# Head parity on the partition halves, and a 64-column solve, in the first mixer

### What is the reference?

```
def attn_rwkv_mixer(x, w_in, ..., w_out, layer_idx):
    p = x @ w_in
    ya = diff_attention_group(p[..., :A_COLS], ...)
    yb = rwkv7_group(p[..., A_COLS:], ...)
    return jnp.concatenate([ya, yb], axis=-1) @ w_out

def step(state, inp):                       # in rwkv7_scan, per head, over 256 tokens
    r_t, d_t, k_t, v_t, kk_t, a_t = inp
    sa = jnp.einsum('bhvk,bhk->bhv', state, -kk_t)
    state = state * d_t[:, :, None, :] + sa[..., None] * (kk_t * a_t)[:, :, None, :] + v_t[..., None] * k_t[:, :, None, :]
    return state, jnp.einsum('bhvk,bhk->bhv', state, r_t)

y = (y - mu) * lax.rsqrt(var + B_LNX_EPS) * hp(lnx_g) + hp(lnx_b)   # rwkv7_group, after the scan
y = y + jnp.sum(r * k * hp(r_k), -1, keepdims=True) * v
return (y.reshape(bn, s, B_WIDTH) * g).astype(pb.dtype)
```

### What does the change do?

The recurrence's operands are laid out with even heads on partitions 0 to 63 and odd heads on 64 to 127, and token chunks in the free dimension. The solve takes M1's compact form with 4 units (of 64 columns, two partition halves) in a batch instead of 4 of 128. Turns into token order are products with an identity or with a diagonal of chunk decays. The state is one tile of 4x64 columns; its decay is applied by ScalarE. The weight splits that GpSimd made in M0 go to VectorE, and GpSimd makes the solve's masks and gating products between them. Attention is scaled and turned before the solve; its half of the product with w_out (16 of 32 products) is made there and kept, and added to x during the solve; after the recurrence the other 16 are made. Rows of w_out are taken in another order. The table of constants loses the 128-column masks. The diff, cut to its core:

```diff
-            for u in range(M0_UNITS):
-                if u not in LOW_BY_VECTOR:
-                    split_low(pool, nc.gpsimd, "M0", u)
...
+            def beside_masks(lv):
+                if lv == 1:
+                    step(TTg(rk, mixT[:, 0:4, :], N[4], ALU.mult), "rk_half")
+                elif lv == 2:
+                    step(TTg(rk, rk, spread(cols[:, 30:34], 2, [P, 4, SEQ]), ALU.mult), "rk_ready")
+                elif lv == 3:
+                    pool.wait_ge(S["scalar_step"], STEP["v_copied"])
+                    step(TTg(bonus_v, V16, g_tm, ALU.mult), "value_gated")
+                elif lv == 4:
+                    step(TTg(bias_g.rearrange(by_chunk, c=NC), g_tm.rearrange(by_chunk, c=NC), spread(lnxb, 1, [P, NC, 4, CS]), ALU.mult), "bias_gated")
+                elif lv == 5:
+                    step(TTg(g_tm.rearrange(by_chunk, c=NC), g_tm.rearrange(by_chunk, c=NC), spread(lnxg, 1, [P, NC, 4, CS]), ALU.mult), "gain_gated")
+            solve_pool(pool, 0, at_, beside_masks)
 
             pool.wait_ge(S["scalar_step"], STEP["bonus_ready"])
-            step(TTg(bonus_v.rearrange("p t (h c) -> p t h c", h=8), V_tm.rearrange("p t (h c) -> p t h c", h=8),
-                     spread(bonus, 3, [P, TT, 8, 64]), ALU.mult), "bonus_v")
-            step(TTg(bonus_v, bonus_v, spread(lnxb, 1, [P, TT, 512]), ALU.add), "bonus_v_bias")
-            step(TTg(bonus_v, bonus_v, g_tm, ALU.mult), "bonus_v_gated")
-            step(TTg(g_tm, g_tm, spread(lnxg, 1, [P, TT, 512]), ALU.mult), "gain_gated")
+            step(TTg(bonus_v, bonus_v, spread(bonus, 2, [P, 16, CS]), ALU.mult), "bonus_v")
+            step(TTg(bonus_v, bonus_v, bias_g, ALU.add), "bonus_out")
...
+        def units(s):
+            return 4 if s < SOLVE1 else 8
+        def batch(s, t, b):
+            n = units(s)
+            return t[:, n * b:n * b + n, 0:CS]
...
         def products(s, bank, b, left, right):
 
-            if s < SOLVE1:
-                for u in range(4):
-                    last = nc.tensor.matmul(ps[:, bank, u * P:(u + 1) * P], left[:, 4 * b + u, :],
-                                            ident if right is None else right[:, 4 * b + u, :], start=True, stop=True)
-                return last
...
+            def by_head(bank, left, right, start=True, stop=True):
+                for t in range(4):
+                    for par in range(2):
+                        last = mm(ps[half(par), bank[0], bank[1] + t * CS:bank[1] + (t + 1) * CS], left(t)[half(par)], right(t)[half(par)],
+                                  start=start and (stop or t == 0), stop=stop, skip_group_check=True)
+                return last
...
+            pe.wait_ge(S["attn_ready"], 3)
+            pe.wait_ge(S["decay_exp"], 4)
+            for tt in range(TT):
+                for h in range(4):
+                    last = nc.tensor.transpose(ps[:, 4 + tt, h * P:(h + 1) * P], y_tok[:, tt, h * P:(h + 1) * P], ident)
+                last.then_inc(S["outs_turned"], 1)
+            def project_out(h, tt, kts):
+                for kt in kts:
+                    last = mm(ps[:, 2 * tt + h, :], xT[:, kt, tt * P:(tt + 1) * P], wv(base + 7 + h, CH)[:, kt, :],
+                              start=(kt == kts[0]), stop=(kt == kts[-1]))
+                return last
+            pe.wait_ge(S["outsT_ready"], 2)
+            pe.wait_ge(S["scalar_step"], STEP["v_copied"])
+            for h in range(2):
+                pe.wait_ge(*w_load(base + 7 + h))
+                for tt in range(TT):
+                    project_out(h, tt, range(0, 4)).then_inc(S["attended"], 1)
+            pe.wait_ge(S["vector_step"], STEP["beta_ready"])
+            pe.wait_ge(S["decay_exp"], 8)
+            for i, src in enumerate((betaT, gammaT)):
+                if i:
+                    pe.wait_ge(S["vector_step"], STEP["factors_ready"])
+                for c in range(NC):
+                    if i:
+                        pe.wait_ge(S["part_out"], 4)
+                    for t in range(4):
+                        for par in range(2):
+                            last = mm(ps[half(par), 4 - 4 * i + c, t * P:(t + 1) * P], src[half(par), t, tokens(c)], KR[half(par), t, :, tokens(c)],
+                                      start=True, stop=True)
                     last.then_inc(S["pairs_done"], 1)
 
+            pe.wait_ge(S["pairs_out"], 2)
+            turn_rows(KR[:, :, 0, :], 4, lambda c, t: one)
             pe.wait_ge(S["pairs_out"], 4)
-            for tt in range(TT):
-                for h in range(8):
-                    last = mm(ps[:, tt, h * 64:(h + 1) * 64], bt_[:, tt * 8 + unit0(h), 0:P], V_tm[:, tt, h * 64:(h + 1) * 64],
-                              start=True, stop=True)
+            pe.wait_ge(S["vector_step"], STEP["lam_rows"])
+            turn_rows(betaT, 6, lambda c, t: lam_rows[:, c, t, :])
+            def beside_solve():
+                pe.wait_ge(S["tm_out"], 1)
+                turn_rows(gammaT, 4, lambda c, t: lam_rows[:, c, t, :])
+                pe.wait_ge(S["pairs_out"], 8)
+                pe.wait_ge(S["tm_out"], 2)
+                for c in range(NC):
+                    last = by_head((6 + c // 2, (c % 2) * 256), lambda t: bt_[:, 4 * c + t, 0:CS], lambda t: V_tm[:, c, t, :])
+                last.then_inc(S["tensor_step"], 1)
+            pe.wait_ge(S["pairs_out"], 8)
+            solve_pe(pe, 0, beside_solve)
...
+                y = (6 + c % 2, 0)
+                if c:
+                    pe.wait_ge(S["state_ready"], c)
+                    if c == 1:
+                        pe.wait_ge(S["scalar_step"], STEP["xk_ready"])
+                    by_head((4, 0), lambda t: XKT[:, c, t, :], lambda t: Sp[:, t, :]).then_inc(S["u_done"], 1)
+                    if c >= 2:
+                        pe.wait_ge(S["y_out"], c - 1)
+                    by_head(y, lambda t: KR[:, t, 1, tokens(c)], lambda t: Sp[:, t, :], stop=False)
+                by_head(y, lambda t: bt_[:, 4 * c + t, CS:P], lambda t: V_tm[:, c, t, :], start=(c == 0), stop=False)
+                if c < 3:
+                    by_head((5, 0), lambda t: gamma_tm[:, c, t, :], lambda t: V_tm[:, c, t, :], stop=False)
 
                 pe.wait_ge(S["u_ready"], c + 1)
-                if c == 0:
-
-                    pe.wait_ge(S["scalar_step"], STEP["bonus_ready"])
                 if c < 3:
-                    rows = slice(r0, r0 + 64)
-                    for h in range(8):
-                        p0 = 64 * (h % 2)
-                        o = ps[p0:p0 + 64, 5, (h // 2) * 64:(h // 2 + 1) * 64]
-                        hc = slice(h * 64, (h + 1) * 64)
-                        mm(o, gamma_tm[rows, tt, hc], V_tm[rows, tt, hc], start=True, stop=False)
-                        last = mm(o, beta_tm[rows, tt, hc], U_[rows, tt, hc], start=False, stop=True)
-                    last.then_inc(S["incr_done"], 1)
-                for h in range(8):
-                    last = mm(ps[r0:r0 + 64, 6 + tt, h * 64:(h + 1) * 64], at_[:, tt * 8 + unit0(h), P + r0:P + r0 + 64],
-                              U_[:, tt, h * 64:(h + 1) * 64], start=False, stop=(h == 7), skip_group_check=True)
-                last.then_inc(S["y_done"], 1)
+                    by_head((5, 0), lambda t: beta_tm[:, c, t, :], lambda t: U_[:, c, t, :], start=False).then_inc(S["incr_done"], 1)
+                by_head(y, lambda t: at_[:, 4 * c + t, CS:P], lambda t: U_[:, c, t, :], start=False).then_inc(S["y_done"], 1)
...
+                for c in (2 * tt, 2 * tt + 1):
+                    last = by_head((2 + tt, (c % 2) * 256), lambda t: Yr[:, 4 * c + t, :], lambda t: one)
+                last.then_inc(S["outs_turned"], 1)
+            for tt in range(TT):
+                turn_outs(tt)
+                pe.wait_ge(S["outsT_ready"], 2 + tt + 1)
+                for h in range(2):
+                    last = project_out(h, tt, range(4, 8))
+                    if tt:
+                        last.then_inc(S["wide_used"], 1)
+                    elif h:
...
+            for i in range(4):
+                h, tt = divmod(i, 2)
+                act.wait_ge(S["attended"], 3 + i)
+                nc.scalar.copy(partial[:, tt, h * 512:(h + 1) * 512], ps[:, 2 * tt + h, :]).then_inc(S["part_out"], 1)
...
+            for c in (1, 2):
+                act.wait_ge(S["state_ready"], c)
+                for t in range(4):
+                    last = nc.scalar.mul(S_scaled[:, t, :], Sp[:, t, :], lamC[:, t, c:c + 1])
+                last.then_inc(S["state_scaled"], 1)
...
-            for u in LOW_BY_VECTOR:
+                if n in (4, 8):
+                    tt = n // 4 - 1
+                    dve.wait_ge(S["part_out"], 4)
+                    link(stt(out=x_tok[:, tt, :], in0=x_tok[:, tt, :], scalar=ALPHA, in1=partial[:, tt, :], op0=ALU.mult, op1=ALU.add))
+            for u in range(6):
...
+            split_low(dve, v, "M0", 6)
             softmax_a(1)
+            split_low(dve, v, "M0", 7)
             softmax_b(1)
```

(15 more changed lines are left out.)

### What does the profiler show before the change?

One profiled execution on the slowest core, in us unless ns is written; L12 is line 12 of the kernel. 1 busy time (PEld: TensorE's weight loads), 2 busy tenths in 40 slices (PEclk: granted clock), 3 DMA queues, 4 the chain that ended last, 5 costly groups with the idle time before them and its releaser, 6 DMA issues.

```text
span 1789.9 us, 28008 instructions
## 1 busy us (share of the span) xinstructions
PE 1619.2 (90%) x11384; PEld 1037.1 (58%) x11384; DVE 748.5 (42%) x1106; ACT 411.1 (23%) x614; POOL 167.6 (9%) x102
## 2 busy tenths in 40 slices
PE   6866977899999999998888999856999999999996
PEld 6865973644444454543887899745745454545442
DVE  2687553422222232223786554554523232222224
ACT  3342221111111111112444632552011111111111
POOL 2434420000000000000200052112000000000000
PEclk9996998799999999999799999978899999999998
DMA  9310006489999999999242100405499999999993
GB/s 336 110 45 0 1 1 247 159 318 407 418 410 413 408 419 413 411 413 375 100 142 95 48 3 5 189 1 216 190 388 412 410 414 415 413 413 414 412 412 139
DMA packets 102701, 471.56 MB, mean 263 GB/s; under 512 B 10064, under 2 KB 11232, under 8 KB 69216
## 3 DMA queue, kind: packets, MB, share of 16 engines
q1 hardware_dynamic: 100480, 463.66, 65.0%
q0 software_dynamic: 2144, 6.78, 1.1%
HBM read 469.35 MB, written 1.05 MB: 263 GB/s over the span
## 4 chain that ended last, share of the span: by engine, by line
PE 81%; DVE 12%; ACT 4%; DMA 2%; issue 1%; POOL 0%; SPq 0%; DVEq 0%; ACTq 0%; POOLq 0%
PE ps L1941 25%; PE ps L1961 13%; PE ps L338 8%; PE ps L1912 7%; PE ps L1985 7%; PE ps L505 3%; PE ps L500 3%; PE ps L1386 3%; PE ps L2055 2%; PE ps L785 2%; PE ps L1953 2%; DMA wide_ring<-in_l_w_in 1%; PE ps L2047 1%; PE ps L1924 1%; DMA arena<-in_l_router_b 1%
## 5 line engine op out<-in xcount | busy, mean ns | idle before, releaser
L1941 PE MATMUL ps<-wide_ring,arena 128*64 128x512 f32 x2048 | 453.6, 595 | 0.0
L1941 PEld LDWEIGHTS ps<-wide_ring,arena 128*64 128x64 f32 x2048 | 141.4, 137 | 265.0 <-issue 261.1
L1961 PE MATMUL ps<-narrow_ring,arena 128*64 128x512 f32 x1024 | 239.3, 598 | 0.0
L338 PE MATMUL ps<-xT_high,w_parts 128*128 128x256 f32 x1120 | 216.7, 293 | 20.6 <-ACT w_parts L314 13.2
L338 PEld LDWEIGHTS ps<-xT_high,w_parts 128*128 128x128 f32 x1120 | 183.3, 199 | 23.4 <-issue 11.3
L2257 DVE TENSOR_TENSOR y_parts<-ps,y_parts 128x512 fp32r<-128x512 f32 x128 | 88.2, 689 | 196.5 <-ACT y_parts L2129 196.5
L2125 ACT ACTIVATE arena<-ps 128x256 f32<-128x256 f32 x64 | 24.7, 386 | 563.4 <-PE ps L1941 563.4
L1912 PEld LDWEIGHTS ps<-one_hots,h_parts 128*128 128x128 f32 x1024 | 132.0, 189 | 34.0 <-issue 24.3
L1985 PE MATMUL ps<-y_parts,one_hots_turned 128*128 128x512 f32 x512 | 146.0, 406 | 0.8 <-DVE y_parts L2257 0.8
L1961 PEld LDWEIGHTS ps<-narrow_ring,arena 128*64 128x64 f32 x1024 | 67.8, 136 | 132.8 <-issue 132.1
L1912 PE MATMUL ps<-one_hots,h_parts 128*128 128x256 f32 x1024 | 140.1, 285 | 2.9 <-DVE one_hots L2225 2.9
(11 more groups left out here) (362 smaller groups left out, 1847.8 us busy)
## 6 DMA issues: line engine op xcount, KB each, us to landing
wide_ring<-in_l_exp_gate SPq DMA_DIRECT2D x128, 1024.0 KB, 9.6
wide_ring<-in_l_exp_up SPq DMA_DIRECT2D x256, 512.0 KB, 11.1
narrow_ring<-in_l_exp_down SPq DMA_DIRECT2D x128, 1024.0 KB, 16.0
wide_ring<-in_l_w_in SPq DMA_DIRECT2D x37, 512.0 KB, 5.1
wide_ring<-in_l_w_in SPq DMA_DIRECT2D x18, 1024.0 KB, 8.8
wide_ring<-in_l_w_out SPq DMA_DIRECT2D x12, 512.0 KB, 5.0
wide_ring<-in_l_w_out SPq DMA_DIRECT2D x6, 1024.0 KB, 8.1
wide_ring<-in_l_sh_gate SPq DMA_DIRECT2D x2, 1024.0 KB, 4.9
```

The lines of the kernel that those rows point to most:

```text
L338: last = nc.tensor.matmul(ps[:, u % 4, half * 256:(half + 1) * 256], lhsT, rhs, start=(n == 0), stop=(n == 3 * KT - 1))
L1941: last = mm(ps[64 * e:64 * e + 64, 4 + p, :], hTe[:, p, kt, 64 * e:64 * e + 64], gu_view((wide0 + 2 * p + e) % RING, kt), start=(kt == 0), ...
L1961: last = mm(ps[64 * e:64 * e + 64, 6 + h, :], turned[:, p, j * P + 64 * e:j * P + 64 * e + 64], narrow[:, slot, j * D + h * 512:j * D + h ...
```

### How long did it take before?

| what | value |
|---|---|
| median of 3 timed executions | 1792.33 us |
| profiled execution | 1791.73 us, span 1789.9 us |
| PE busy over the span | 1619.2 us (90%) |
| DVE / ACT / POOL busy | 748.5 / 411.1 / 167.6 us |
| granted PE clock 140 to 147 us, 190 to 227 us | 0.50, 1.00 |
| PE busy 120 to 140 us, 140 to 147 us, 257 to 272 us | 7.45, 0.00, 5.42 us |
| DMA from 340 to 380 us, 380 to 420 us | 200, 415 GB/s |

### What was expected?

It took the first mixer's chain of waits through one engine after another as the bound, so savings arrive almost whole. Terms 18 - 3 + 9 + 13 - 11 + 14 + 4 + 3 = 47 us: 1792 to 1745 us, range 1728 to 1768.

### Did it help?

Change in run time: -3.6%.

The kernel after takes 1727.47 us (median of 4, 1726.2 to 1728.66) beside 1791.36 us for the kernel before: ratio 0.9636, 95% interval 0.9623 to 0.965, or 64 us less. The profiled execution's span is 1726.5 us.

What follows compares the result with a forecast made beforehand.

Steps and rivals of the forecast that it cites:

- the solve's term: First mixer's solve, 47.90 us on the chain: compact products and shorter copies leave perhaps 33 us with waits, saving about 18 us.
- turns beside it: Turns put beside the solve in the first mixer: 3 us taken off the solve's saving.
- the recurrence over the chunks: 235.37 to 256.39 us: loses block diagonal products and three of four state operations per chunk; 12 us instead of 21, saved 9.
- the end: Output products at the first mixer's end, 16.57 us for 38 records and as much again: half leave, saving 13 us.
- the early half: Output products returning ahead of the solve, from about 143 us for some 15 us: 11 us added.
- the smaller turns and pairs: Ahead of the solve: 64-column products, masks chunk by chunk and the first block product overlapping the solve save 14 us.
- GpSimd's leaving: Attention stage: seven more VectorE splits cost 16 us, GpSimd's splits and slowed operations leaving bring 20 us; saved 4 us.
- the order of the roots: Attention stage: decays placed ahead of the roots save 3 us more.

### Why was the prediction right in its direction and short in its size?

The forecast was 1745 us, 47 us less; measured were 1727.47 us, 64 us less. The step that failed is the size of the solve's term. The solve is the inversion of the 64x64 triangular matrices inside the recurrence.

The main cause of the 64 us is that the first mixer's recurrence works on 64x64 matrices of two heads at once instead of block diagonal ones of 128x128. The solve alone fell from 58.1 to 34.3 us, and the first three chunks behind it from 21.0 to 8.8 us, together 36 of the 62.4 us that the first mixer lost. Of the rest, 11.5 us are the turns and pairs ahead of the solve, which became products of the same small kind, and 10.0 us the attention stage; the half of w_out's products made early cost 14.3 us ahead of the solve and saved 14.4 at the end. The solve's gain has two parts that need each other. With only the products of the kernel before made small, its solve took 46.8 us, TensorE waited for wide operations of VectorE, the granted clock fell to 0.50 behind it, and the kernel gained 7.4 us; with only the subtractions and copies of the kernel after made wide again, its solve took 43.5 us and the kernel 7 to 9 us more.

- The forecast said that the solve would save 18 us, less 3 us for turns beside it. It saved 23.8 us. This is the step that was mis-sized most: it counted one piece of 47.90 us on the chain of waits as the whole solve, while the solve ran from 169.67 to 227.73 us, 58.1 us, with the first level's products and hand-overs in front of that piece. Its 18 us do not follow from its own numbers either, as 47.90 - 33 = 14.9 us; that slip brought the forecast 3 us nearer by luck. The solve also started at a clock of 0.70 before and 1.00 after, some 3 us of the gain, for which the forecast had no term. What it said of the time after, 33 us and 3 us beside, was near: 34.3 us in all. That TensorE paces it held too: with each product issued twice the solve took 26.3 us more.
- It said that the recurrence over the chunks, up to the head norm, would save 9 us, ending at 12 us. It takes 8.8 us and saved 12.2. Five groups of 16 records of 64x64 take 2.57 us in a chunk, and the state update is one VectorE operation of 0.43 us on the chain instead of four of 0.42 to 0.44 (one of them took 2.00 us in the first chunk). Over the three chunks VectorE's stretches fell from 7.2 to 1.5 us, 5.7 of the 12.2 us, and the products account for the other 6.5.
- It had no term for the products ahead of the first chunk and for the head norm; they saved 2.0 and 2.8 us.
- It said that the end would save 13 us by half the products with w_out. It saved 14.4. The last piece before the change was 48 records in 20.88 us, and the forecast had read 38 of them, 16.57 us, since its window ended there; what it called as much again was 16 records in 9.71 us.
- It said that the early half would add 11 us ahead of the solve and the smaller turns and pairs save 14. Together they cost 2.7 us instead of saving 3. The early half of the products with w_out held TensorE for 15.74 us until 151.54 us, 14.3 us past VectorE's beta (the operand that the pairs wait for). The turns and pairs fell from 22.4 us (147.26 to 169.67) to 10.9 us (151.54 to 162.41), which saves 11.5. The early half is worth nothing: with it made late the kernel took 1729.0 us beside 1727.5. All it brings is clock for the turns and pairs behind it, which took 13.5 us without it, at a clock of 0.80.
- It said that the attention stage would gain 4 us from GpSimd's leaving and 3 us from the order of the roots. Beta was ready 10.0 us earlier. ScalarE's tanh came 6.5 us earlier (122.45 to 115.99 us). With the splits back on GpSimd it came 6.7 us later again and beta 6.7 us later, so that is the splits' share, more than the 4 us. The other 3 us lie behind the tanh. There the roots' order changed, and two operations of VectorE that took 3.24 and 2.80 us beside GpSimd's multiplications before take 1.22 us after, when GpSimd stands idle; no run parts the two. The Trainium skill, in SBUF — State Buffer, section Who interferes with whom, says that a VectorE operation with two inputs in SBUF contends with GpSimd instructions that read SBUF, and that one of the two is blocked for the other's whole instruction; it names tensor_scalar as able to contend as well, and tensor_reduce as never contending. By that rule the trace agrees: in the kernel before, a reduction beside a split at 96.3 us took 1.21 us, as in the kernel after without one, while other operations of 0.2 to 1.2 us took up to 5.5 us, as they ended when a split of 4.5 to 4.9 us did or one length of their own behind it.

The signs held in all terms but one, the stretch between beta and the solve. The errors are +8.8 us in the solve, +3.2 in the chunks, +4.8 in two stretches left out, +1.4 at the end, +3.0 in the attention stage and -5.7 ahead of the solve: 15.5 us, against a forecast that was 17.5 us too long. So the direction came from a right mechanism, and 8.8 of the 15.5 us of error are the solve.

Left open: the divisions above that rest on rows alone, within the chunks, at the solve's start and behind the tanh, were not tested by a run of their own.

### What carries over to other kernels?

When a pipeline of engines is paced by one, making that one's work small pays only down to the next engine's pace, so shrink both; small products alone gave here 11.3 us in the solve and lost 5.0 us behind it, small products with narrow copies and a clock at full speed from the start gave 23.8 us. Read the length of a stage between two marks and not from the longest piece on its chain. Work moved from the end of a chain into a gap earns only as much as the gap is really idle: 15.7 us of products put before operands that were ready after 1.4 us were merely moved.

### What did the runs show of the hardware?

- Products of 64x64 on opposite halves of the partitions start 29 ns apart (1792 records in 52.9 us), while those of 128x128 on the full array start 113 ns apart (424 in 47.9 us): a quarter, though a record has half the columns. The Trainium skill, in TensorE: Matmul & The Clock Gate, section Packing small matmuls — row/col tiling, has small matmuls at different tile positions running concurrently in the array. The trace agrees. That records overlap does not show it, as those of 128x128 last 276 ns and overlap too, but two groups of the kernel before do. Both are products of one shape, with 64 output rows and 128 columns, at a clock of 1.00; the first alternates between the two halves of the output's partitions (59 ns apiece), the second stays in one half (109 ns):

```profile
231.51 1.90 PE ps L724 x32
...
236.43 0.87 PE ps L743 x8
```

- The clock depended on what the other engines did. With small products and 512-column copies TensorE was busy 36.6 of 46.8 us in the solve and the clock came out at 0.83 over it and at 0.50 right after; with 256-column copies it was busy 32.8 of 34.3 us and kept 1.00; with these made 512 columns wide again it was busy 36.9 of 43.5 us, at 0.92.
- A VectorE operation on 4 columns took 3.86 us beside a GpSimd split, 0.23 us without it.
